# Down products of two feed-forwards as 2x2 block products in seven, and modulation panels in 48 parts

### What is the reference?

```python
for layer in range(DEPTH):                       # DEPTH = 2
    ...
    h = _rmsnorm(x, norm_ffn[layer])
    gu = h @ ffn_w_gu[layer]                     # 1024 x 5632
    x = x + (jax.nn.silu(gu[..., :2816]) * gu[..., 2816:]) @ ffn_w_down[layer]   # 2816 x 1024
return _rmsnorm(x, final_gain)
```

```python
... = jnp.split(jax.nn.silu(c) @ ada_w[i] + ada_b[i], 6, axis=-1)
... = jnp.split((jax.nn.silu(c_ctx) @ ada_w[i] + ada_b[i])[None], 6, axis=-1)
```

### What was edited?

The down product of each layer becomes `DownQuads`: output tiles in pairs (4 units), the contraction tiles in pairs (11), the tokens in halves of 256. Each unit has seven products of 11 matmuls. GpSimd forms three sums and one difference of weight blocks for each unit; VectorE forms token differences of the hidden pairs between the quads (`pair_differ`, in part in place) and once more in the first unit (`late_differ`). VectorE adds the products into `x`. Modulation is computed in 48 parts of two contraction tiles, two 1 MB buffers instead of four, one part after each head unit from the third on and after each second quad product up to the sixth; its transposes move to the seventeenth quad, ahead of the down product. The gate of a quad now uses the two `silu` buffers in turn. The weights are laid out anew ahead of the launch (`quarters`, `quadrants`), and the attention tables of the second layer are fetched after the down product.

```diff
+class DownQuads:
+    COUNT, DEPTH = KT // 2, FT // 2
+    ORDER = ("first", "second", "two", "three", "one", "four", "last")
+    FINAL = ("first", "second", "two", "three", "last", "one", "four")
...
+            self.slots += [ring.place((self.formed, self.at(u, "three"))), ring.place((self.formed, self.at(u, "three"))),
+                           ring.place((self.formed, self.at(u, "second")), (self.summed, 4 * u + 3)),
+                           ring.place((self.formed, self.at(u, "last")))]
...
+    def sum_weights(self, g, u):
+        s1, s2, s4 = self.sums
+        if u:
+            after(g, self.formed, self.at(u - 1, "one"))
+        self.slots[4 * u + 1].landed(g)
+        self.slots[4 * u + 3].landed(g)
+        g.tensor_tensor(s1, self.block(u, 1), self.block(u, 3), ALU.add).then_inc(self.summed.sem, 1)
+        self.slots[4 * u].landed(g)
+        after(g, self.summed, 4 * u)
+        g.tensor_tensor(s2, s1, self.block(u, 0), ALU.subtract).then_inc(self.summed.sem, 1)
+        g.tensor_tensor(self.block(u, 1), self.block(u, 0), self.block(u, 1), ALU.subtract).then_inc(self.summed.sem, 1)
+        if u:
+            after(g, self.formed, self.at(u - 1, "four"))
+        else:
+            after(g, self.gated.formed, 7 * self.gated.quads - 1)
+        self.slots[4 * u + 2].landed(g)
+        after(g, self.summed, 4 * u + 1)
+        g.tensor_tensor(s4, self.block(u, 2), s2, ALU.subtract).then_inc(self.summed.sem, 1)
+
+    def product(self, pe, u, name):
...
+        if n < 4:
+            after(pe, gated.quad, 8 * (gated.quads - 1) + 3 + n)
+        else:
+            after(pe, *self.read(n - 4))
+        if name in ("first", "second", "last"):
+            self.slots[4 * u + ("first", "", "second", "last").index(name)].landed(pe)
+        else:
+            after(pe, self.summed, 4 * u + ("one", "two", "three", "four").index(name))
+        lhs = {"first": self.block(u, 0), "second": self.block(u, 2), "two": s2, "three": self.block(u, 1), "one": s1,
+               "four": s4, "last": self.block(u, 3)}[name]
+        for j in range(self.DEPTH):
+            t1, t2 = gated.pair_deltas[j]
+            rhs = {"first": gated.tile_half(2 * j, 0), "second": gated.tile_half(2 * j + 1, 0), "two": t2,
+                   "three": gated.tile_half(2 * j, 1), "one": t1, "four": gated.tile_half(2 * j + 1, 1),
+                   "last": gated.late_delta(j)}[name]
...
+            m = pe.matmul(self.bank(u, name), lhs[:, j * P:(j + 1) * P], rhs, start=(j == 0), stop=(j == self.DEPTH - 1))
+        m.then_inc(self.formed.sem, 1)
...
 class Modulation:
-    STRIPS, STRIP, WIDTH, GROUPS = 4, 32, 256, 12
+    STRIPS, STRIP, WIDTH, GROUPS, PARTS = 4, 32, 256, 12, 4
...
-    def fetch(self, sp, g, weights):
-        if g:
-            after(sp, self.done, g - 1)
-        for s in range(self.STRIPS):
-            sp.dma_start(self.panels[:, s, :], weights[g // 6][g % 6 * self.STRIPS + s, :, :]).then_inc(self.landed[s].sem, 16)
+    def fetch(self, sp, n, weights):
+        if n >= 2:
+            after(sp, self.done, n - 2)
+        sp.dma_start(self.panels[:, n % 2, :], weights[2 * n // self.parts][n % (self.parts // 2)]).then_inc(self.landed[n % 2].sem, 16)
...
-    def group(self, pe, g):
+    def part(self, pe, n):
+        g, i = divmod(n, self.PARTS)
...
-        for t in range(KT):
+        after(pe, self.landed[n % 2], n // 2)
+        for t in range(2 * i, 2 * i + 2):
             for s in range(self.STRIPS):
...
+                def ada_between(q, i):
+                    n = 4 + 3 * q + i
+                    if n < mod.parts:
+                        mod.part(pe, n)
+                    elif q == 16 and i == 0:
+                        mod.turn(pe)
...
-                def down_stage(d, norm, turn):
-                    d.unit(pe, 0)
-                    turn()
-                    for n in range(1, 10):
-                        d.unit(pe, n)
-                        norm.sum(pe, n - 1)
+                def down_stage(d, norm):
+                    for u in range(d.COUNT - 1):
+                        for name in d.order(u):
+                            d.product(pe, u, name)
+                        if u:
+                            norm.sum(pe, 2 * u - 2)
+                            norm.sum(pe, 2 * u - 1)
+                    after_product = {"second": (4, 5), "last": (6,), "one": (7,), "four": (8, 9)}
+                    for name in d.FINAL:
+                        d.product(pe, d.COUNT - 1, name)
+                        for n in after_product.get(name, ()):
+                            norm.sum(pe, n)
...
-                down_stage(down0, norm2, lambda: mod.turn(pe))
-                unit(pe, proj2, slot2, "vin0")
-                norm2.sum(pe, 9)
-                for name in proj2.names[1:10]:
+                mixer_end(out0, norm1, gated0, ada_head, ada_between)
+                after(pe, mod.added, 1)
+                down_stage(down0, norm2)
+                for name in proj2.names[0:10]:
                     unit(pe, proj2, slot2, name)
...
             @block.vector
...
-                def down_stage(d, norm, add):
-                    for i in range(9):
-                        d.add(v, i)
-                        if i == 0:
-                            add()
+                def down_stage(d, norm):
+                    for u in range(d.COUNT):
+                        d.adds(v, u, lambda: d.gated.late_differ(v) if u == 0 else None)
                     norm.factor(v, 0)
                     for t in range(KT):
                         norm.out(v, 0, t)
-                    d.add(v, 9)
                     norm.factor(v, 1)
                     for t in range(KT):
                         norm.out(v, 1, t)
```

More of the change, by code:

```diff
@@ L108, with __init__ @@
 class Slot:
-    def __init__(self, buf, turns, i, gate):
-        self.buf, self.turns, self.i, self.gate = buf, turns, i, gate
+    def __init__(self, buf, turns, i, gates):
+        self.buf, self.turns, self.i, self.gates = buf, turns, i, gates
     def fetch(self, sp, src):
-        if self.gate is not None:
-            after(sp, *self.gate)
+        for gate in self.gates:
+            after(sp, *gate)
         sp.dma_start(self.buf[:, 0:src.shape[-1]], src).then_inc(self.turns.sem, 16)
@@ L274, with __init__ @@
     HEAD = 3
-    def __init__(self, k, ring, norm, h, hidden, silu, sums, parts, deltas):
+    def __init__(self, k, ring, norm, h, hidden, silu, sums, deltas, pair_deltas, late_deltas):
         self.k, self.norm, self.h, self.hidden, self.silu_ = k, norm, h, hidden, silu
-        self.sums, self.deltas = sums, deltas
-        self.first, self.u2, self.u3 = parts
-        self.gate_lo, self.gate_hi = silu[:, 0, 0:HALF], silu[:, 0, HALF:SEQ]
+        self.sums, self.deltas, self.pair_deltas, self.late_deltas = sums, deltas, pair_deltas, late_deltas
         self.units = [(t, 0, HALF) for t in range(self.HEAD)] + [(t, HALF, SEQ) for t in range(self.HEAD)]
@@ L361, in sum_weights, with gate_half, tile_half, pair_differ @@
         g.tensor_tensor(s4, self.block(q, 0, 1), s2, ALU.subtract).then_inc(self.summed.sem, 1)
-    def quad_products(self, pe, q):
+    def gate_half(self, q, s):
+        return self.silu_[:, q % 2, s * HALF:(s + 1) * HALF]
+    def tile_half(self, t, s):
+        return self.hidden[:, t, s * HALF:(s + 1) * HALF]
+    def pair_differ(self, v, j):
+        t1, t2 = self.pair_deltas[j]
+        low, high, far = self.tile_half(2 * j, 0), self.tile_half(2 * j, 1), self.tile_half(2 * j + 1, 1)
+        after(v, self.product, 2 * j + 1 + self.HEAD if j else 2 * self.HEAD - 1)
+        v.tensor_tensor(t1, high, low, ALU.subtract).then_inc(self.pair.sem, 1)
+        v.tensor_tensor(high, far, high, ALU.subtract).then_inc(self.pair.sem, 1)
+        after(v, self.pair, 3 * j)
+        v.tensor_tensor(t2, far, t1, ALU.subtract).then_inc(self.pair.sem, 1)
+    def late_delta(self, j):
+        (many, _), (last, _) = self.late_deltas
+        return last if j == FT // 2 - 1 else many[:, j, :]
+    def late_differ(self, v):
+        (many, subtracted), (last, last_subtracted) = self.late_deltas
+        n = FT // 2 - 1
+        after(v, self.pair, 3 * n + 2)
+        far = self.hidden[:, 0:2 * n, 0:HALF].rearrange("p (j s) t -> p j s t", s=2)[:, :, 1, :]
+        v.tensor_tensor(many, far, subtracted, ALU.subtract).then_inc(self.late.sem, 1)
+        v.tensor_tensor(last, self.tile_half(2 * n + 1, 0), last_subtracted, ALU.subtract).then_inc(self.late.sem, 1)
+    def quad_products(self, pe, q, between):
         t1, t2, t3, t4 = self.deltas
@@ L370, in product @@
             m.then_inc(self.formed.sem, 1)
+            if i % 2:
+                between(q, i // 2)
         self.slots[self.HEAD + q].landed(pe)
@@ L408, in quad_gates @@
         after(a, self.quad, 8 * q + 5)
-        a.activation(self.gate_hi, self.gate_hi, ACT.Silu).then_inc(self.gates.sem, 1)
+        a.activation(hi, hi, ACT.Silu).then_inc(self.gates.sem, 1)
```

(183 more changed lines are left out.)

105 lines of the change are left out of this document (58 added, 47 removed).

### Where does the old version spend its time?

One profiled execution on the slowest core, in us unless ns is written; L12 is line 12 of the kernel. 1 busy time (PEld: TensorE's weight loads), 2 busy tenths in 40 slices (PEclk: granted clock), 3 DMA queues, 4 the chain that ended last, 5 costly groups with the idle time before them and its releaser, 6 DMA issues. The chain is left out here.

```text
span 3002.3 us, 33976 instructions
## 1 busy us (share of the span) xinstructions
PE 2828.2 (94%) x14492; PEld 1676.9 (56%) x14492; DVE 962.8 (32%) x1889; ACT 522.0 (17%) x1121; POOL 306.6 (10%) x242
## 2 busy tenths in 40 slices
PE   7998999999999999999997998789879989996998
PEld 4443477888464448888556656788523334432332
DVE  2325533443002333344103355554212231112223
ACT  2334410000001231000002322342200010011001
POOL 1000003332010001344000300110000000000000
PEclk9999999999999999999998999998989999997999
DMA  7211036665222111222202201000399942019994
GB/s 249 95 42 42 28 113 249 242 231 205 77 84 84 69 41 67 96 90 85 79 33 118 71 15 71 24 24 2 134 396 420 419 204 84 0 51 388 418 420 182
DMA packets 68590, 430.98 MB, mean 144 GB/s; under 512 B 8042, under 2 KB 8857, under 8 KB 21464
## 3 DMA queue, kind: packets, MB, share of 16 engines
q1 hardware_dynamic: 63640, 412.48, 35.5%
q0 software_dynamic: 4800, 16.33, 1.5%
HBM read 422.33 MB, written 13.79 MB: 145 GB/s over the span
## 5 line engine op out<-in xcount | busy, mean ns | idle before, releaser
L254 PE MATMUL bank<-arena,weight_ring 128*128 128x512 f32 (+1 forms) x1264 | 422.9, 491 | 0.0
L254 PEld LDWEIGHTS bank<-arena,weight_ring 128*128 128x128 f32 x1264 | 238.1, 190 | 170.1 <-issue 154.0
L2293 PE MATMUL bank<-weight_ring,tokens_T 128*64 128x512 f32 x1024 | 231.2, 603 | 1.5 <-issue 1.5
L369 PE MATMUL bank<-h,weight_ring 128*128 128x256 f32 x912 | 216.5, 380 | 2.0 <-DVE arena L320 2.0
L369 PEld LDWEIGHTS bank<-h,weight_ring 128*128 128x128 f32 x912 | 172.4, 190 | 29.7 <-issue 6.7
L1035 PE MATMUL bank<-h,weight_ring 128*128 128x512 f32 (+2 forms) x464 | 183.3, 548 | 5.3 <-DVE h L202 3.4
L2780 PE MATMUL bank<-h,weight_ring 128*128 128x256 f32 (+1 forms) x576 | 173.1, 457 | 8.5 <-ACT h L2075 8.5
L3428 PE MATMUL bank<-h,weight_ring 128*128 128x512 f32 x384 | 168.1, 601 | 3.7 <-DMA weight_ring<-in_sc_in 3.7
L2293 PEld LDWEIGHTS bank<-weight_ring,tokens_T 128*64 128x64 f32 x1024 | 77.9, 139 | 151.5 <-issue 145.5
L2780 PEld LDWEIGHTS bank<-h,weight_ring 128*128 128x128 f32 x576 | 109.6, 193 | 70.7 <-issue 55.9
L369 PE MATMUL bank<-h,arena 128*128 128x256 f32 x608 | 143.6, 379 | 0.0
(11 more groups left out here) (415 smaller groups left out, 3493.9 us busy)
## 6 DMA issues: line engine op xcount, KB each, us to landing
weight_ring<-in_w_gate SPq DMA_DIRECT2D x64, 1024.0 KB, 24.4
weight_ring<-in_w_up SPq DMA_DIRECT2D x64, 1024.0 KB, 26.2
weight_ring<-in_w_down SPq DMA_DIRECT2D x64, 1024.0 KB, 26.0
arena<-in_ada_w SPq DMA_DIRECT2D x48, 1024.0 KB, 8.9
weight_ring<-in_gu SPq DMA_DIRECT2D x44, 1024.0 KB, 4.9
weight_ring<-in_down SPq DMA_DIRECT2D x22, 1024.0 KB, 4.8
weight_ring<-in_sc_in SPq DMA_DIRECT2D x12, 1024.0 KB, 11.3
weight_ring<-in_ev_in SPq DMA_DIRECT2D x8, 1024.0 KB, 6.3
```

The lines of the kernel that those rows point to most:

```text
L254: m = pe.matmul(bank, self.slots[i].buf[:, at * P:(at + 1) * P], self.src(c)[:, lo:hi], start=(c == 0), stop=(c == self.kt - 1))
L369: m = pe.matmul(self.bank(q, i), weights[:, c * P:(c + 1) * P], tokens[:, c, :], start=(c == 0), stop=(c == 3))
L2293: m = pe.matmul(self.k.bank[e * CAP:(e + 1) * CAP, 3 + j, :], self.tok_T[:, r % 2, 4 * half + c, e * CAP:(e + 1) * CAP], slot.buf[:, c * D ...
```

### How fast was the old version?

| what | value |
|---|---|
| median of three runs | 3002.62 us |
| the profiled execution: its own time, its span | 3004.14 us, 3002.3 us |
| PE busy | 2828.2 us (94%) |
| DVE, ACT, POOL busy | 962.8, 522.0, 306.6 us |
| mean granted TensorE clock, as a share of full speed | 0.972 |
| first and last start of down and output-projection matmuls (L254) | 346.0, 1599.1 us |
| waits of PE from 560 to 1000 us | one, 1.3 us |

### What did the forecast say?

The prediction took TensorE as the limit, busy almost throughout the two feed-forwards. Its terms, 35 - 9 - 9.5 - 2, made about 15 us faster: 2988 us, 8 in 10 between 2976 and 3001.

### What happened to the run time?

Run time stayed within half a per cent, down by 0.26%.

The kernel after takes 2995.72 us (median of 12 runs, 2991.05 to 3000.87), the kernel before 3002.65 us in the same comparison. The ratio is 0.9974, with a 95% interval of 0.9964 to 0.9983: 7 us faster, where 15 us was forecast. The profiled execution took 2995.45 us, its span is 2993.6 us, and its mean granted clock 0.970.

A forecast was written before the change was run, and what follows sets the result against it.

The forecast's parts named there:

- the norm behind the first down product: First layer's norm tail: the first half's factor starts after the last unit's additions, so TensorE waits about 4.5 us for projections.
- 2 us of waits: Start of the down product stage: some 2 us go to waits where weight sums and token deltas arrive.
- Down products: TensorE in both down products: 135.5 us instead of 153 a layer, saving about 18 us each, 35 us in both.
- Modulation in 48 parts: Modulation between quad products: 36 more interruptions at about 0.25 us for entry and exit give back about 9 us.
- The strongest way to slower: Modulation panels in two buffers: if each landed in 8.9 us, sixteen waits of about 5 us would end at 3070 us.
- The norm behind the second down product: Second layer's norm tail: first half's factor and outputs, previously hidden behind the last product, move the end out about 5 us.

### Why the direction held and the gain was half of what the prediction gave

The kernel became 7 us faster, 2995.72 us; the forecast was 15 us, 2988, with a range of 2976 to 3001 that holds the time. The direction held and the costs that it named came, but one term, the norm behind the first down product, was less than half of what it measured, because a cost that it did not name stood in the same place. The main cause of the measured outcome: seven block products instead of eight take 36.9 us off the two down products, and three things give most of it back, the norm behind the first down product (10.7 us), the finer modulation (10.1) and the norm behind the second (4.9). That leaves 11.2 us; the two profiled executions differ by 8.7, and the other 2.5 lie in stretches that are not shown to belong to the change. In the forecast's own terms the norm was 6.2 us too small and modulation 1.1; 1.9 us more from the down products, and 2 us of waits that did not come, made up for about half of that, so the time lies nearer to the forecast than its terms do.

- **Down products: 35 us were expected off TensorE.** Without the 1.6 us of transposes that moved out of the stage, the first is 18.6 us shorter (159.2 to 139.0, less 1.6) and the second 18.3 (157.3 to 139.0). A record of 256 columns kept the 0.22 us it had before, and no weight sum, token difference or ring slot made TensorE wait; the 2 us set aside for such waits at the start were not needed. Pricing by busy time of the same record shape, in a stage where TensorE never waits, was sound.
- **Modulation in 48 parts: 9 us were expected.** With that change alone in the kernel before, it took 11.5 us longer (ratio 1.0038, 1.0025 to 1.0051), and the stretch from the first gated unit to the down product 10.1 us longer. That is 0.28 us for each of the 36 more interruptions, for the 0.25 read from one group between two products. The Trainium skill, page "TensorEngine Tiling (Array Packing)", section "Key Properties", says that changing the tiling mode drains TensorE; the parts use four column strips and the quads the full array, and the trace agrees with a cost at each such change, though it does not show what the 0.28 us consist of.
- **The strongest way to slower did not come.** Panels asked for one at a time landed in 5.0 us, not 8.9, and TensorE waited for none. That fits the reading that the 8.9 us of before came from asking for four panels together.
- **The norm behind the second down product: 5 us were expected, 4.9 measured.** The first half's factor and outputs were put behind the last addition, so they came out from under the last product.
- **The norm behind the first down product: this is the step that failed in size.** The prediction had TensorE wait about 4.5 us there; the stretch grew by 10.7. It saw the factor move behind the last addition, but not what the outputs would then meet. The attention tables are fetched after the down product now, so GpSimd's mask additions began at 904.11 us, in the middle of the eight outputs. Two outputs took 4.19 and 4.18 us instead of 0.48, and TensorE waited for outputs twice, 2.46 and 2.91 us. And each of these waits was followed by 4 us at a granted clock of 0.57 and 0.59, near the lower of its two levels (1.2 GHz of 2.4): by these figures some 1.7 us each, an estimate. With the mask additions held back until the outputs were done, the outputs took 3.26 us again and 5.0 of the 10.7 us came back in that stretch; without them the term would have been 5.6 us for the 4.5 expected. With the factor computed ahead of the last product's addition instead, the outputs were done before the masks began, both of the waits for them and the clock's falls were gone, 9.4 us came back here and 3.5 in the second layer, and the kernel took 2983.89 us beside 3005.72 for the kernel before.

The Trainium skill, page "SBUF — State Buffer", section "SBUF: two separate sides", says of the port pair that VectorE and GpSimd share that it is "an exclusive lock, not a bandwidth split", and that where VectorE has two SBUF inputs and the GpSimd operation reads SBUF, whichever starts first holds it for its whole instruction and the other is blocked. The trace agrees: of the eight outputs, which read two operands in SBUF, six took 0.48 us and two about as long as one mask addition (4.19 and 4.18 us, for 8.23 of the two additions), and none anything in between.

A little stays open. In the two profiles the second block, whose instructions are the same, took 1393.4 us before and 1397.1 after; most of it lies in one stretch, from 1808 to 1815 us after, where the clock is 0.51 while TensorE is busy throughout, in part with products over 8 partitions only; the kernel before has a clock of 1.00 in the same work. The executions with one step changed had 1393.6, 1396.9 and 1399.9, and the first of these has the old down products with a similar dip. So the 3.7 us are not shown to belong to the change. Nor are the 1.2 us ahead of the first gated unit, which came at 430.0 to 433.8 us in the five executions.

### What carries over to other kernels?

When a product is cut into fewer columns, look at what was hidden under its last matmuls: here the order of VectorE's last additions and the norm's factor decided about 13 us, nearly twice what the whole change brought. A fetch that is moved later moves the work of the engine behind it too, so ask beside which of VectorE's instructions that work will now run. And breaking a stage of small matmuls into more pieces between full-array products has a price for each piece, which one group in the trace of before is enough to read.

### What did the runs show of the hardware that was not expected?

A GpSimd addition of 1792 columns stopped a VectorE instruction for its whole length, 4.19 us for 0.48, two times in a row; the instructions beside it kept their time. A TensorE wait of 2.46 us, with a wait of 0.97 us and four matmul records of 256 columns ahead of it, was followed by 4 us at a clock of 0.57, while a wait of 0.96 us alone was followed by a clock of 1.00. The clock also fell to 0.51 for 7 us in a stretch where TensorE was busy all the time, some of its products there over 8 partitions only, in a part of the program that was not changed.
